# Hybrid decoder layer on eight cores: scores and values of the wide attentions issued in groups of two key tiles

### What is the reference?

```python
def block(i):                                   # differential attention, 4 heads, 2 x 64 score dims, 128 value dims
    qi = lax.dynamic_slice_in_dim(q, i * Q_BLOCK, Q_BLOCK, axis=3)
    s = jnp.einsum('bhcqd,bhckd->bhcqk', qi, k).astype(jnp.float32)
    s = jnp.where(mask, s, jnp.finfo(jnp.float32).min)          # causal
    p = jax.nn.softmax(s, axis=-1)
    a = (p[:, :, 0] - lam * p[:, :, 1]).astype(v.dtype)
    return jnp.einsum('bhqk,bhke->bhqe', a, v)
...
h = x * (1.0 + scale1) + shift1
proj = h @ w_in[l]
attn_out = _diff_attention(...)                 # rope on q and k first, rmsnorm of each head behind
sgu_out = _spatial_gating(gelu(proj[..., o3:]), ...)
mix = jnp.concatenate([attn_out, sgu_out], axis=-1) @ w_o[l]
x = _layernorm(ALPHA * x + gate1 * mix, ln1_g[l], ln1_b[l])
h2 = x * (1.0 + scale2) + shift2
ffn = _swiglu(h2, w_gate[l], w_up[l], w_down[l])
x = _layernorm(ALPHA * x + gate2 * ffn, ln2_g[l], ln2_b[l])
```

### What does the change do?

In the two wide attentions `ahead` is 2. The scores of key tiles n + 2 and n + 3 are now issued one behind the other, and then the values of key tiles n and n + 1, at each even n; the filler that stood behind value n and the filler behind value n + 1 both come behind the two values. Where `ahead` is 1 (the other six attentions) the list is as before. No instruction is added or taken away, and buffers are the same.

```diff
@@ -261,9 +261,10 @@
         work = list(work)
         for h in range(4):
             for kt in range(nkt):
-                n = h * nkt + kt + ahead
-                out += [("score", gb) + st for st in steps[n:n + 1]]
-                out += [("value", gb, h, kt)]
+                n = h * nkt + kt
+                if n % ahead == 0:
+                    out += [("score", gb) + st for st in steps[n + ahead:n + 2 * ahead]]
+                    out += [("value", gb) + st for st in steps[n:n + ahead]]
                 passed += weight[kt]
                 while work and spent + work[0][1] / 2 <= total * passed / whole:
                     out += [work[0][0]]
```

### Where does the old version spend its time?

How to read it: one execution, slowest core, us unless ns; L and a number is a source line. 1 busy time by engine, 2 the same in 40 slices (tenths; PEclk the granted TensorE clock), 3 DMA queues, 4 the chain that set the end, 5 groups by cost and what they waited for, 6 DMA issues and landing times.

```text
span 1890.9 us, 27712 instructions; the slowest of 8 cores (1867.8 to 1890.9 us)
## 1 busy us (share of the span) xinstructions
PE 1707.8 (90%) x10080; PEld 845.9 (45%) x10080; DVE 901.4 (48%) x1718; ACT 619.4 (33%) x965; POOL 201.4 (11%) x209
## 2 busy tenths in 40 slices
PE   0759599998889798998899999999999999999997
PEld 0334344445444444445444444444444444444443
DVE  1126267573548685765563516235262352623515
ACT  0234345657643556667411111111111111111110
POOL 1102201010011111031320000000000000100001
PEclk9879799999989899998899999999999999999999
DMA  9999913231223323168797302103021030210201
GB/s 153 158 187 128 129 31 95 87 82 59 57 54 107 106 73 96 51 131 127 130 170 152 123 0 80 55 21 114 1 87 47 23 112 1 90 45 25 88 1 67
DMA packets 141273, 157.89 MB, mean 83 GB/s; under 512 B 74323, under 2 KB 111443, under 8 KB 141142
## 3 DMA queue, kind: packets, MB, share of 16 engines
q1 hardware_dynamic: 83894, 118.88, 21.6%
q0 software_dynamic: 57248, 37.23, 15.8%
HBM read 147.17 MB, written 33.55 MB: 96 GB/s over the span
## 4 chain that ended last, share of the span: by engine, by line
PE 73%; DMA 10%; DVE 6%; issue 4%; ACT 3%; POOL 2%; SPq 0%; DVEq 0%; ACTq 0%; POOLq 0%
PE bank L643 16%; PE pair L624 14%; PE pair L629 14%; PE bank L551 6%; PE pair L470 4%; PE pair L529 4%; PE bank L503 3%; PE bank L470 3%; ACT P L740 2%; PE pair L503 2%; DMA wd_sb<-w_down 2%; DMA xbuf<-x 2%; DMA kT<-ada_w 2%; DMA w_in_sb<-w_in 1%; PE bank L598 1%
## 5 line engine op out<-in xcount | busy, mean ns | idle before, releaser
L740 ACT ACTIVATE P<-pair 128x1024 bf16<-128x1024 f32 (+1 forms) x320 | 282.4, 898 | 182.6 <-PE pair L534 105.2
L624 PE MATMUL pair<-h2T,wg_sb 128*128 128x512 bf16 x1408 | 332.6, 379 | 0.3 <-issue 0.3
L629 PE MATMUL pair<-h2T,wu_sb 128*128 128x512 bf16 x1408 | 332.6, 379 | 0.0
L1086 DVE TENSOR_TENSOR gT<-pair,sg 128x512 bf16<-128x512 f32 x176 | 121.0, 691 | 420.4 <-PE pair L629 420.4
L643 PE MATMUL bank<-wd_sb,gT 128*128 128x512 bf16 x1408 | 308.8, 379 | 1.9 <-DMA wd_sb<-w_down 1.9
L806 ACT ACTIVATE sg<-pair 128x512 f32<-128x512 f32 x176 | 105.1, 597 | 568.5 <-PE pair L624 568.5
L629 PEld LDWEIGHTS pair<-h2T,wu_sb 128*128 128x128 bf16 x1408 | 137.8, 98 | 166.1 <-issue 0.2
L624 PEld LDWEIGHTS pair<-h2T,wg_sb 128*128 128x128 bf16 x1408 | 137.7, 98 | 166.3 <-issue 0.4
L643 PEld LDWEIGHTS bank<-wd_sb,gT 128*128 128x128 bf16 x1408 | 137.7, 98 | 162.0 <-issue 2.4
L551 PE MATMUL bank<-V,P 128*128 128x129 bf16 x2176 | 186.2, 228 | 3.0 <-ACT P L740 2.6
L470 PE MATMUL pair<-w_in_sb,hT 128*128 128x512 bf16 x664 | 164.2, 386 | 8.5 <-DVE rtmp L932 2.6
(11 more groups left out here) (143 smaller groups left out, 1648.2 us busy)
## 6 DMA issues: line engine op xcount, KB each, us to landing
xbuf<-x SPq DMA_DIRECT2D x64, 512.0 KB, 5.3
y<-xbuf SPq DMA_DIRECT2D x32, 512.0 KB, 3.0
xt<-y SPq DMA_DIRECT2D x32, 512.0 KB, 4.5
xr<-y SPq DMA_DIRECT2D x32, 512.0 KB, 3.6
y<-xr SPq DMA_DIRECT2D x32, 512.0 KB, 2.6
wg_sb<-w_gate POOLq DMA_DIRECT2D x11, 512.0 KB, 21.1
wu_sb<-w_up POOLq DMA_DIRECT2D x11, 512.0 KB, 24.2
wd_sb<-w_down POOLq DMA_DIRECT2D x11, 512.0 KB, 30.4
```

Of the source, the lines that this page charges most:

```text
L624: mm = pe.matmul(banks[bg][:, :], wg[f // 2][:, kc, (f % 2) * 128:(f % 2 + 1) * 128], h2T[:, kc, :], start=(kc == 0), stop=(kc == 7))
L629: mm = pe.matmul(banks[bu][:, :], wu[f // 2][:, kc, (f % 2) * 128:(f % 2 + 1) * 128], h2T[:, kc, :], start=(kc == 0), stop=(kc == 7))
L740: a = act.activation(out=Pt[n % 3][:, :, q0:512], in_=pairs[pair_of(gb, kt)][:, :, q0:512], func=AF.Exp, scale=0.125)
L1086: i = v.tensor_tensor(out=gT[:, f, :], in0=banks[2 * (f % 2) + 1][:, :], in1=sg[f % 2][:], op=ALU.mult)
```

### What were the times without the change?

| | before |
|---|---|
| median of 3 runs | 1904.39 us (1885.75 to 1912.49) |
| profiled execution | 1892.08 us, span 1890.9 us |
| cores' spans | 1867.8 to 1890.9 us |
| PE busy | 1707.8 us (90%) |
| DVE busy | 901.4 us (48%) |
| ACT busy | 619.4 us (33%) |
| POOL busy | 201.4 us (11%) |
| chain that ended last | PE 73%, DMA 10%, DVE 6%, issue 4%, ACT 3% |

### Faster or slower?

Slower: a run takes 0.93% more time than it did.

| | before | after |
|---|---|---|
| median of 22 runs | 1908.35 us | 1921.14 us |
| ratio to before (see below) | | 1.0093, 95% interval 1.0054 to 1.0132 |
| profiled execution | 1892.08 us | 1905.73 us |
| fourth attention, median of the 8 cores | 99.4 us | 114.3 us |
| last attention, median of the 8 cores | 93.0 us | 92.9 us |

The kernel became slower by 0.93%, some 18 us on 1892. (The medians include executions in which one die ran slower; the ratio leaves those out.) An attention is timed here from one ScalarE table load to the next, a head from the end of the table load, or from the copy that ends the head before it, to the copy that ends it (`osb`, the first of three). On core 6, whose trace of before stands above, the last attention by this measure runs from 829 to 922 us.

What follows compares the result with a forecast made beforehand. TensorE was taken to set the pace in the two wide attentions, with ScalarE close. Added waits of 12 us less 6 us of saved turns made 6 us longer: likeliest median 1908 us, range 1889 to 1926.

Steps and rivals of the forecast that it cites:

- What bounds the stage: In the two wide attentions TensorE sets the pace, 0.88 us per key tile without filler; ScalarE is close, 0.95 us per exponential.
- The gain: In both wide attentions, half the turns between scores and values go: 0.16 us per pair, 10 us at most, 6 counted.
- The exposure: At 22 places (fillers ScalarE reads, ends of heads) the second score waits 0.56 us more behind a copy: 12 us.
- the sum for the fourth attention: In the fourth attention, TensorE's waits for exponentials were to grow from 8.6 us to about 16 us.
- The slower way that was named: Second score waits 0.6 us for its exponential in all 64 pairs: 38 us, 1943 us; over 2% slower, chance 0.04.

### Why the prediction fell short

The prediction was "6 us longer, 1908 us": slower, but by a third of what was measured. (6 us on the 1904.4 us that it started from is 1910.) The measured change is 1.0093, some 18 us (10 to 25). The time lay in the range; the size of the change did not come out.

**Main cause.** In the first head of the fourth attention, which carries eight blocks of transposes of the next block's input, grouping two key tiles made one serial chain of TensorE and ScalarE: transposes, their copy by ScalarE, the exponential behind it in ScalarE's order, the second score, 16 values, transposes again. That head went from 22.9 to 33.6 us, 10.7 of the 15 us that the fourth attention lost. With the change taken back in that head alone, the fourth attention fell from 114.3 to 103.7 us. With the grouping left in and only ScalarE's copies moved behind both exponentials of a group, the head took 23.4 us at full clock. That kernel took 1.0005 (0.9994 to 1.0016) of before, with the fourth attention still 5 to 8 us over before and the last one 3 to 6.5 us under it.

**What bounds the stage: only half right.** The prediction said that TensorE sets the pace and ScalarE is close. In the first head ScalarE was the busier (19.59 of 23 us, TensorE 18.16), and TensorE already waited 5.8 us for exponentials there (core 0). There was little slack for a copy or an exponential to be late in. The prediction's rows were of key tiles without transposes.

**The gain: right in kind and about right in size.** Fewer turns between 64-row scores and 128-row values were to save 0.16 us per pair of key tiles. A pair with a filler of the output projection fell from 2.63 to 2.42 us, 0.21 us. The count of 6 us for both attentions is 0.75 us per head; in heads two to four of the last attention, those at granted clock 1.00 took 21.4 us before, and 20.7 us with the grouping and the copies behind both exponentials. The Trainium skill, TensorEngine Tiling (Array Packing), "Key Properties", says that a change of tiling mode drains TensorE. The 0.21 us agrees in direction.

**The exposure: right in mechanism, and nearly right in size.** The prediction priced 0.56 us more at each filler that ScalarE reads and at each end of a head, as only one score instead of a score and a value lies between. For the fourth attention that is 15 x 0.56 = 8.4 us, and some 16 us of waits for exponentials in all. On core 0 these waits went from 8.6 to 18.0 us, 9.4 more. In the last attention, with four such fillers and three ends of heads, they went from 8.6 to 11.5 us, and gain and loss cancelled (93.0 to 92.9 us).

**The step that failed is the sum for the fourth attention: it held nothing but these waits.** 8.4 us less about 3 us of gain is 5 us; it measured 15. Two terms were put at nothing, and they make about 8 of the missing 10 us:

- Two blocks of transposes behind one group. All filler of this attention shares one bank, so the second block waits for the copy of the first. Before, a score and a value stood between and covered it, and there was no such wait. After, there are three, 2.9 us together. The prediction never looked for fillers that meet one another. With at most one block per group, the waits are gone and the head fell from 33.6 to 27.1 us on the cores that kept full clock; that fall also holds the next point and one block that moved into the second head. PSUM — Partial Sum Buffer in the Trainium skill, "PSUM bank collisions raise a hardware error", asks for a semaphore between engines on one bank. The trace has it: the 0.96 us ahead of the second transposes ends with ScalarE's copy.
- The granted clock. In that head it was 1.00 before and 0.85 after on core 0, and 16 values took 1.92 us in a group at the lower level instead of 1.08. A group with one block took 5.10 and 5.01 us there and 3.72 us at full clock, 2.7 us in two groups. Behind them, 16 values and a filler of the output projection at the lower level took 1.94 and 1.23 us instead of 1.08 and 1.03, 1 us more. In the second head, cores with clock 1.00 took 23.2 us and those with 0.93 took 24.8, another 1.6 us. Before it fell, TensorE had been busy 2.29 of 5 us. TensorE: Matmul & The Clock Gate in the Trainium skill, "What's actually happening", says that the gate passes fewer pulses according to how busy TensorE has been. The trace agrees in direction: TensorE was busy 18.16 of 23 us in the head before, and 21.30 of 33.5 us after, part of that at the lower level.

2.9 + 2.7 + 1 + 1.6 is 8.2 us; 1 us more is the exposure beyond its price. The split is an estimate from core 0 and from single groups, and is not exact.

**What made the clock low is only in part shown.** With the change as made, the first head had a granted clock of 0.72 to 0.85 on all eight cores, before the change of 1.00 on six. Where the copies were moved behind the exponentials, six cores of eight had it at 1.00 or 0.93 and took 23.4 to 24.6 us. So the low clock went with the waits. But where the copies were moved and at most one block stood behind a group, three cores still had 0.83; the head took 19.7 us there instead of 18.0.

**The slower way that was named** (the second score waits in every group) was not it: the groups with filler of the output projection do not wait at all.

**What stays open.** Moving the copies made heads three and four of the fourth attention up to 2.6 us longer than with the change as made, with a wait of 3.23 us for VectorE, and the same heads stayed long when at most one block of transposes stood behind a group as well (28.3 and 27.7 us). That kernel ended level with before (0.9994, 0.9943 to 1.0044) although its last attention fell from 93 to 86.5 us. Whether the later copies or the lower clock there make those heads long was not tried.

### What carries over to other kernels?

When two steps of a software pipeline are merged into one, write out both engines' orders side by side: every item that stood between the steps now stands either in front of both or behind both, and an item that one engine produces and the other must clear first (a copy, an exponential) can close a loop. Price the loop, not the one wait: here the wait that was priced came out nearly as priced, and what followed from it, waits on a shared buffer and a lower clock, cost almost as much again. Look also for fillers that share a buffer and were kept apart only by the work between them.

### What did the hardware show?

The granted clock followed the groups: in the regular stop-and-go of the first head it went down and up with every second group (0.71, 0.95, 0.74 in stretches of 5 us on core 0), while before, in the same head, it stayed at 1.00 on six of eight cores. The same 33.6 us came out on four of the eight cores to 0.1 us, and 34.9 us on three others, so the pattern is part of the schedule and not of a core. By the estimate above, the waits of 1 to 1.5 us each thus cost about 4 us more in the first head than their own length.
